# The samples' attention over cached values in fp32r, high and low probabilities side by side

**Profile.** The page is one execution under the profiler, slowest core; times in us unless marked ns, Lnnn a source line. Parts: engine busy times, 40 slices in busy tenths (PEclk is TensorE's granted clock), DMA queues, the critical chain, the costliest instruction groups (busy, mean ns, idle before and its releaser), DMA issues.

```text
span 949.5 us, 13601 instructions; the slowest of 8 cores (941.9 to 949.5 us)
## 1 busy us (share of the span) xinstructions
PE 914.5 (96%) x5538; PEld 688.2 (72%) x5538; DVE 597.2 (63%) x619; ACT 544.7 (57%) x689; POOL 86.2 (9%) x132
## 2 busy tenths in 40 slices
PE   4999999999999999999999999999999999999896
PEld 4678988989898888888879756666666666655553
DVE  5874743453333243345252479999898898887886
ACT  4845733333323333334242469898887888868774
POOL 0000000000011100100101002220100101012111
PEclk9999999999999999999999999999999999999998
DMA  8699777579995247265565897999999999999993
GB/s 258 220 277 238 209 211 212 156 218 236 203 246 179 92 153 233 112 218 191 175 215 184 254 330 249 344 341 344 334 337 343 347 335 337 348 339 344 334 343 102
DMA packets 34195, 240.77 MB, mean 254 GB/s; under 512 B 5050, under 2 KB 5210, under 8 KB 8200
## 3 DMA queue, kind: packets, MB, share of 16 engines
q1 hardware_dynamic: 30692, 227.81, 76.1%
q0 software_dynamic: 3440, 12.08, 4.0%
HBM read 237.49 MB, written 19.12 MB: 270 GB/s over the span
## 4 chain that ended last, share of the span: by engine, by line
PE 78%; DMA 13%; DVE 5%; ACT 2%; SPq 1%; issue 1%; ACTq 0%; DVEq 0%
DMA w_raw<-in_w_up 7%; PE unit_a L500 5%; PE unit_b L500 5%; PE unit_b L501 5%; PE unit_a L501 5%; PE unit_a L502 5%; PE unit_b L502 5%; DMA w_raw<-in_w_down 3%; PE unit_a L479 3%; PE unit_a L480 3%; PE unit_a L481 3%; PE unit_b L479 3%; PE unit_b L480 3%; PE unit_b L481 3%; DMA w_raw<-in_w_own 2%; PE own L479 2%
## 5 line engine op out<-in xcount | busy, mean ns | idle before, releaser
L1306 DVE TENSOR_TENSOR w_low<-w_raw,w_high 128x1024 fp32r<-128x1024 f32 (+1 forms) x270 | 447.1, 1694 | 74.5 <-ACT w_high L966 74.3
L966 ACT ACTIVATE w_high<-w_raw 128x1024 fp32r<-128x1024 f32 (+1 forms) x270 | 376.8, 1433 | 197.6 <-PE unit_b L502 129.1
L500 PE MATMUL unit_a<-x_parts,w_high 128*128 128x260 f32 x400 | 114.7, 287 | 2.4 <-DVE w_low L1306 2.4
L500 PE MATMUL unit_b<-x_parts,w_high 128*128 128x258 f32 x400 | 115.5, 289 | 0.0
L501 PE MATMUL unit_a<-x_parts,w_high 128*128 128x260 f32 x400 | 113.6, 284 | 0.0
L501 PE MATMUL unit_b<-x_parts,w_high 128*128 128x258 f32 x400 | 113.6, 284 | 0.0
L502 PE MATMUL unit_a<-x_parts,w_low 128*128 128x260 f32 x400 | 113.0, 282 | 0.0
L502 PE MATMUL unit_b<-x_parts,w_low 128*128 128x258 f32 x400 | 112.3, 281 | 0.0
L1325 DVE TENSOR_TENSOR unit<-unit_b,inv_rms 128x258 f32<-128x258 f32 x27 | 11.5, 427 | 159.5 <-PE unit_b L502 159.4
L500 PEld LDWEIGHTS unit_a<-x_parts,w_high 128*128 128x128 f32 x400 | 75.6, 189 | 7.2 <-issue 5.9
L500 PEld LDWEIGHTS unit_b<-x_parts,w_high 128*128 128x128 f32 x400 | 75.2, 188 | 3.3 <-issue 3.2
(11 more groups left out here) (350 smaller groups left out, 1428.0 us busy)
## 6 DMA issues: line engine op xcount, KB each, us to landing
w_raw<-in_w_up SPq DMA_DIRECT2D x88, 1024.0 KB, 19.7
w_raw<-in_w_down SPq DMA_DIRECT2D x44, 1024.0 KB, 30.6
w_raw<-in_w_units SPq DMA_DIRECT2D x27, 1024.0 KB, 8.8
w_raw<-in_w_own SPq DMA_DIRECT2D x20, 1024.0 KB, 6.5
w_raw<-in_w_out SPq DMA_DIRECT2D x12, 1024.0 KB, 6.4
out_k_moved<-in_cache_k SPq DMA_DIRECT2D x14, 584.0 KB, 11.7
out_v_moved<-in_cache_v SPq DMA_DIRECT2D x14, 584.0 KB, 13.5
w_raw<-in_w_out_late SPq DMA_DIRECT2D x4, 1024.0 KB, 6.3
```

Source lines behind the costliest of these rows:

```text
L500: pe.matmul(out, WH[s][:, w], XH[:, k, t], start=k == 0, stop=False)
L966: act.activation(WH[part][:, n], RAW[slot][:, n], ACT.Copy).then_inc(hi_done, 2 // len(pieces(c)))
L1306: dve.tensor_tensor(WL[part][:, n], RAW[slot][:, n], WH[part][:, n].bitcast(F32), ALU.subtract).then_inc(lo_done, 2 // len(pieces(c)))
```

**Timings so far.**

| | us |
|---|---|
| median of 3 runs | 950.78 (950.09 to 951.25) |
| the profiled execution, its own time | 951.31 |
| its span, from the first to the last instruction, on core 7 | 949.5 |
| spans of the eight cores | 941.9 to 949.5 |
| TensorE busy on core 7 | 914.5 |
| VectorE busy | 597.2 |
| ScalarE busy | 544.7 |

**Task.**

```
s = q . k_cached * 128**-0.5 - slope * distance
o = sum over the three windows of softmax(s) . v_cached, weighted by their denominators
```

**Modification.** The product of the samples' probabilities with the cached values is no longer fp32 but three fp32r products, in two matmuls per block. ScalarE copies the cached values to `cache_v_high` (fp32r) and VectorE subtracts the rest into `cache_v_low`. The probabilities are divided by their sum before the turn (`norm_done`), and after it kept as high and low halves side by side, 8 columns per block. The high values are multiplied by all 8 columns, the low values by the 4 high ones. The result has 8 rows; the last matmul of `turn_mixed` adds the rows of high and low probabilities by a constant matrix (`sample_sums`) in place of a transpose. The own keys' part stays fp32, in a tile of its own. The loads of the convolution's constants move on POOL's queue from ahead of head 0 to behind the last head's product, since `cache_v_high` takes their place.

```diff
+    VL, _ = place("cache_v_low", [P, KB * HD], s, F32R)
     VO, s = place("cache_v", [P, KB * HD], s)
...
-    PTS, s = place("probs_sample_t", [P, KB + 1, NQ], s)
+    PTS, s = place("probs_sample_t", [P, KB, 2 * NQ], s, F32R)
+    PTO, s = place("probs_sample_own_t", [NT, NQ], s)
...
+    VH, r = place("cache_v_high", [P, KB * HD], o_q, F32R)
...
         def turn_probs(h):
-            pe.wait_ge(exp_done, 2 * h + 2)
+            pe.wait_ge(norm_done, h + 1)
+            pe.wait_ge(exp_done, 2 * h + 1)
...
-                pe.wait_ge(pt_read, 4 * h)
+                pe.wait_ge(pt_read, 3 * h)
+                pe.wait_ge(ps_low, h)
...
         def mix_values(h):
-            pe.wait_ge(v_old_in, 16 * (h + 1))
+            pe.wait_ge(vo_low, h + 1)
+            pe.wait_ge(ps_low, h + 1)
...
-            out = T1[0:NQ, 2 * P:3 * P]
+            out = T1[0:2 * NQ, 2 * P:3 * P]
             for j in range(KB):
-                pe.matmul(out, PTS[:, j, :], VO[:, j * HD:(j + 1) * HD], start=j == 0, stop=False)
-            pe.matmul(out, PTS[0:NT, KB, :], VTO[:, :], start=False, stop=True).then_inc(pv_done, 1)
+                v = slice(j * HD, (j + 1) * HD)
+                pe.matmul(out, PTS[:, j, :], VH[:, v], start=j == 0, stop=j == KB - 1, skip_group_check=True)
+                pe.matmul(out[0:NQ, :], PTS[:, j, 0:NQ], VL[:, v], start=False, stop=False, skip_group_check=True)
+            pe.matmul(out[0:NQ, :], PTO[:, :], VTO[:, :], start=False, stop=True, skip_group_check=True).then_inc(pv_done, 1)
...
         def turn_mixed(h):
-            turn(T1[:, 3 * P + PQ:3 * P + NT], MROW[0:NQ, 1, :], NQ).then_inc(m_turned, 1)
+            pe.matmul(T1[:, 3 * P + PQ:3 * P + NT], MROW[0:2 * NQ, 1, :], SUMS, start=True, stop=True, skip_group_check=True).then_inc(m_turned, 1)
...
         def probs_out(h):
...
-            act.activation(PTS[:, 0:KB, :], M1[:, first:first + KB * NQ].rearrange("p (b q) -> p b q", b=KB), ACT.Copy).then_inc(pt_read, 1)
-            act.activation(PTS[0:NT, KB, :], M1[0:NT, first + KB * NQ:first + (KB + 1) * NQ], ACT.Copy).then_inc(pt_read, 1)
+            act.activation(PTS[:, :, 0:NQ], M1[:, first:first + KB * NQ].rearrange("p (b q) -> p b q", b=KB), ACT.Copy).then_inc(ps_high, 1)
+            act.activation(PTO[:, :], M1[0:NT, first + KB * NQ:first + (KB + 1) * NQ], ACT.Copy).then_inc(pt_read, 1)
+
+        def values_high(h):
+            act.wait_ge(v_old_in, 16 * (h + 1))
+            if h:
+                act.wait_ge(pv_done, h)
+            act.activation(VH[:, :], VO[:, :], ACT.Copy).then_inc(vo_high, 1)
...
         def mixed_rows(h):
-            act.activation(MROW[0:NQ, 1, :], T1[0:NQ, 2 * P:3 * P], ACT.Copy, scale=SM[0:NQ, 29:30]).then_inc(mrow_done, 1)
+            act.activation(MROW[0:2 * NQ, 1, :], T1[0:2 * NQ, 2 * P:3 * P], ACT.Copy).then_inc(mrow_done, 1)
```

On ScalarE, in round h (1 to 7):

```diff
             if h >= 2:
                 mixed_high(h - 2)
+            values_high(h - 1)
             exps(h - 1)
```

On ScalarE, behind the rounds:

```diff
         for n in split_at(OUT_C - 1) + split_at(OUT_C):
             hi(n)
+        values_high(HEADS - 1)
         exps(HEADS - 1)
```

On VectorE, the end of `softmax_out` and two new functions:

```diff
             dve.reciprocal(SM[0:NQ, 29:30], SM[0:NQ, 28:29]).then_inc(inv_done, 1)
+            dve.wait_ge(inv_done, 2 * h + 2)
+            dve.tensor_scalar(PS[:, :], PS[:, :], SM[0:NQ, 29:30], None, ALU.mult).then_inc(norm_done, 1)
+
+        def values_low(h):
+            dve.wait_ge(vo_high, h + 1)
+            dve.tensor_tensor(VL[:, :], VO[:, :], VH[:, :].bitcast(F32), ALU.subtract).then_inc(vo_low, 1)
+
+        def probs_low(h):
+            first = (1 + NBLK) * PQ
+            dve.wait_ge(ps_high, h + 1)
+            dve.wait_ge(pt_read, 3 * (h + 1))
+            dve.tensor_tensor(PTS[:, :, NQ:2 * NQ], M1[:, first:first + KB * NQ].rearrange("p (b q) -> p b q", b=KB), PTS[:, :, 0:NQ].bitcast(F32), ALU.subtract).then_inc(ps_low, 1)
```

On VectorE, in round h:

```diff
             unit_out(12 + 2 * h, 0)
             softmax_out(h - 1)
             unit_out(12 + 2 * h, 1)
+            values_low(h - 1)
...
+            probs_low(h - 1)
             unit_out(13 + 2 * h, 0)
```

On VectorE, behind the rounds:

```diff
         softmax_out(HEADS - 2)
+        values_low(HEADS - 2)
+        probs_low(HEADS - 2)
...
         softmax_in(HEADS - 1)
+        values_low(HEADS - 1)
         for n in split_at(OUT_C - 1) + split_at(OUT_C):
             lo(n)
         softmax_out(HEADS - 1)
+        probs_low(HEADS - 1)
```

On POOL's queue:

```diff
-        pool.wait_ge(qt_done, 2)
-        alone()
-        for dst, name in ((WC[:, :, :], "w_conv"), (BC[:, :], "b_conv"), (CIN[:, :, :], "conv_in")):
-            pool.dma_start(dst, A[name]).then_inc(conv_in, 16)
         for h in range(HEADS):
...
+        pool.wait_ge(pv_done, HEADS)
+        alone()
+        for dst, name in ((WC[:, :, :], "w_conv"), (BC[:, :], "b_conv"), (CIN[:, :, :], "conv_in")):
+            pool.dma_start(dst, A[name]).then_inc(conv_in, 16)
         pool.wait_ge(chunk_done, OUT_C)
         pool.wait_ge(conv_in, 16 * 3)
```

More of the change, by code:

```diff
@@ L170 @@
 CONSTANTS = (("tri", 112), ("own_sums", 216), ("own_groups", 8), ("own_causal", 72), ("ident", 128), ("row_masks", 8),
-             ("g_ffn", 16), ("g_gla", 8))
+             ("g_ffn", 16), ("g_gla", 8), ("sample_sums", 8))
 class Order:
@@ L241, in build @@
     assert r <= o_q
+    VH, r = place("cache_v_high", [P, KB * HD], o_q, F32R)
+    assert r <= o
     WC, r = place("w_conv", [P, 3, 2 * FT], o_q)
@@ L314, in build @@
     IDENT, MASKS, GF, GG = NEWC[:, 0:128], NEWC[:, 128:136], NEWC[:, 136:152], NEWC[:, 152:160]
+    SUMS = NEWC[0:2 * NQ, 160:164]
     ET, o = place("decay_total", [P, GH, 2], o)
@@ L376, in build @@
     oms_done, osqrt_done = sem("oms_done"), sem("osqrt_done")
+    norm_done, vo_high, vo_low, ps_high, ps_low = [sem(n) for n in ("norm_done", "vo_high", "vo_low", "ps_high", "ps_low")]
     score_done, s_read, max_done, exp_done, inv_done = sem("score_done"), sem("s_read"), sem("max_done"), sem("exp_done"), sem("inv_done")
@@ L620, in mix_values @@
         def mix_values(h):
-            pe.wait_ge(pt_read, 4 * (h + 1))
+            pe.wait_ge(pt_read, 3 * (h + 1))
             pe.wait_ge(turn_read, 2 * (13 + h))
@@ L1829, in _constants @@
         "row_masks": masks, "tri": r[:, None] > r[None, :],
-        "ident": np.eye(P),
+        "ident": np.eye(P), "sample_sums": np.concatenate([np.eye(NQ)] * 2),
     }
```

**Predicted.** TensorE bounds up to 573 us, then the weight stream, whose resumption follows TensorE. TensorE's work -3.7, head 0 3.8 + 1.5, head 7 10.3 + 1.5 make +13.4 on 950.78: 964 us, range 953 to 976.

**Effect.** New time over old: 1.0137, so slower.

The changed kernel takes 964.05 us, the median of four runs (962.49 to 964.42); the kernel before, on the same chip, 951.0. The ratio is 1.0137 [1.0124, 1.015]: 13.0 us slower. Its profiled execution took 964.14 us with a span of 962.3; core 2 is its slowest core, as core 7 was of the profile before.

What follows compares the result with a forecast made beforehand.

Steps and rivals of the forecast that it cites:

- TensorE's path at full price: Before 573 us, every microsecond on TensorE's path shifts the weight stream's resumption and the end, so counts in full.
- rival (c): Stalls paid from TensorE's idle 6.9 us at 850 to 942, the DMA stream holding its schedule: 947 us; chance 0.05.
- The product: Samples' values' product: 14 narrow fp32r instructions at 0.065 us, 0.91 us a head, gaining 5.7 us over 8 heads.
- Rival (a): Values' product: narrow fp32r at fp32's rate, 983 us, chance 0.12; middle rate of 0.12 us each, 970, chance 0.14.
- The small prices on TensorE: Per head 0.15 us for the fp32-to-fp32r passage and 0.1 for the last fp32 turn; 2.0 us in all.
- Heads 1 to 6 at nothing: New ScalarE and VectorE work in these heads costs nothing; at most 2 us a head without cover.
- Head 0: Late values hold copy, exponentials and normalisation; TensorE turns the probabilities 3.8 us late, bounds nothing to 5.5.
- Head 7: Late values, then four weight halves ahead of the normalisation: TensorE stands 10.3 us, bounds 4.5 to 12.5.
- The clock: TensorE resumes at its lower clock behind each of the two stalls: 1.5 us each, 0 to 2.
- Rival (b): Values land in time: head 0 costs nothing, head 7 4.5 us plus the clock, 953 us; chance 0.06.
- The moved loads at nothing: Convolution constants' loads fall before the idle DMA time and cost nothing; 0.8 us if that room were gone.
- What would show it: Signs: product 0.9 us, TensorE gaps of 4 and 10 us, none in six heads, longer DMA idle at 573.

Runs made afterwards that it cites:

- experiment 6: Changed kernel with the values' copy and low-value subtraction moved behind the exponentials and normalisation in all eight heads: 1.0009 of the kernel before.
- experiment 9: Kernel of experiment 8 with TensorE's wait for low values and low probabilities moved behind the prompt's product: 0.9953 of the kernel before, 946.44 us.
- experiments 2: Changed kernel with the values' copy and low-value subtraction moved behind exponentials and normalisation in head 7 alone: 1.0067 of the kernel before.
- experiment 8: Kernel of experiment 6 without the normalisation ahead of the turn, the samples' queries doubled to 8 score rows: 0.9963 of the kernel before.
- experiments 3: Changed kernel with the values' copy and low-value subtraction moved behind exponentials and normalisation in heads 0 to 6 alone: 1.0073 of the kernel before.
- experiment 7: Kernel of experiment 6 with head 7's normalisation moved between the two pairs of weight halves on VectorE: 0.9969 of the kernel before.
- experiment 4: Kernel before with only the loads of w_conv, b_conv and conv_in moved behind the last head's product: 0.9997 of the kernel before.

**Why the prediction was right and where it was wrong.**

The prediction said 964 and the time is 964.05. The mechanism was right: two waits, behind the landings of heads 0 and 7, and the clock behind them. That the number is right to 0.1 us is luck, since four terms of the sum were off, in both directions, and cancel.

**TensorE's path at full price: right but for about 1 us.** In the two profiles the first matmul of the feed-forward is 13.3 us late in the mean of the cores, the last one over the down weights 11.9, and the mean span is 11.9 us longer; the slowest core's time grew by 13.0. Of the 1.4 us made good, 0.4 lie in the feed-forward's first matmuls: before, they ran at the lower clock on cores 1 and 7, 1.6 us on each, and after on none. Then the lag stays at 12.95 us up to the 1200th of the feed-forward's 1680 matmuls (822 us before) and falls to 11.9 by the 1400th (868 us), where TensorE had waited 0.75 us for split weights in the mean and now waits 0.01. So rival (c), by which the stream of weights absorbs shifts, has a core of truth of about 1 us. As a forecast of the whole it is refuted in both directions: in 6 the time follows the waits, and in experiment 9 the 4.4 us gained ahead of the feed-forward are 4.5 in the time.

**The product: mechanism right, size a little low.** The 14 narrow fp32r instructions take 0.81 us, 0.058 each, and not 0.91. The proportion from the 258-column row (0.060) was the better of the two candidates, the 0.065 of the turns the worse: the turns are fp32. Rival (a) is out in both forms: its prices were 3.25 and 1.68 us a head. The Trainium skill (TensorE: Matmul & The Clock Gate, "Back-to-back issue gap") gives about 81 ns for such a pair; the trace does not agree, with 58 ns for weight loads of 8 and 4 columns.

**The small prices on TensorE: one misplaced.** The passage from fp32 to fp32r was put at 0.15 us a head. It is not there: the first narrow instruction shows 0.06 like the rest. Instead the fp32 matmul behind them pays 0.09 (0.31 for 0.22 the pair). The matmul that adds the rows costs 0.16 more (a turn of 0.06 and a pair of 0.31, for 0.21 together), and not 0.1. Per head the sum is -0.81 + 0.09 + 0.16 = -0.56 us, 4.5 in all where 3.7 was forecast.

**Heads 1 to 6 at nothing: right.** No core shows a wait of TensorE there. The nearest to one is head 4 on core 2, where the values took 8.2 us to land and ScalarE's copy waited 0.7 us for them. The new work costs what the rows of before gave: 0.95 us for the copy (0.92), 1.08 for the low values (1.0), 0.71 for the normalisation (0.8).

**Head 0: right in kind, one instruction missed.** Core 7, on which the forecast was worked out, waits 4.75 us, not 3.8; the mean of the cores is 4.05. The step that failed is "0.92 for the copy, 2.0 for both exponentials ... = 303.2": it left out a table load. ScalarE's timeline before, core 7, and after, core 2:

```profile
...
286.83 1.28 ACT L1015 ACT_TABLE_LOAD   x1
289.08 0.72 ACT L1015 ACTIVATE probs<-probs,stats 66x512 f32<-66x512 f32 x1 [0.97 <-DVE stats L1345]
...
```

```profile
...
301.04 0.95 ACT L1019 ACTIVATE cache_v_high<-cache_v 128x896 fp32r<-128x896 f32 x1 [13.02 <-DMA cache_v<-in_v]
302.01 1.28 ACT L1034 ACT_TABLE_LOAD   x1
303.30 0.72 ACT L1034 ACTIVATE probs<-probs,stats 66x512 f32<-66x512 f32 x1
...
```

Before, the load of the exponential's table ran while ScalarE had nothing to do and nobody saw it; the exponential came 1 us after its end. It stands in the program ahead of the first exponential, and so now behind the copy, which waits 13.0 us for the landing. So 1.28 us went on the path. Landing to turn took 5.1 us in place of 3.9, on core 2 as on core 7. The Trainium skill (ScalarE: Activation LUTs, "What ACT_TABLE_LOAD costs") states 1283 ns for the load and 1380 ns of drain on top; the trace shows the first, and the exponential starts at 303.30, right at the load's end, with no such second part.

**Head 7: right in kind, the landing mis-sized.** Predicted 10.3 us, measured 8.1 on core 7 and 8.19 in the mean. The step that failed is "landed 10.3 us later": the values came 8.3 us after issue on core 7, 8.9 on core 2 and 8.4 in the mean. The price was one core's: before, head 7's landing took 8.3 to 10.8 us over the cores, 9.7 in the mean, and core 7, with 10.3, lay above it. From there to the turn it took 555.80 - 548.25 = 7.55 us, forecast as 552.6 - 545.0 = 7.6. The lower bound, "even with values in time this order costs 4.5", was not tried: experiments 2 and 6 measure 3.14 to 3.17 us on the cores, with the low values moved behind. With their 1.08 us ahead of the halves again my estimate is 4.2. A landing is not a property of the transfer: the cores of one execution spread by 1.6 us in head 7's wait, and two of experiment 8 had 11.2 and 11.3 us for its landing. Why it was 1.3 us quicker in the mean here than in the profile before stays open.

**The clock: mis-sized, too low.** 1.5 us were taken for each wait. Measured from the first turn of the probabilities to the first matmul of the values' product, the mean of the cores is 10.27 us in head 0 and 7.45 in head 7, where kernels at the full clock take 7.84 (experiments 3 and 6) and 4.98 (experiment 7): 2.4 and 2.5 us, 4.9 for 3.0. The cores range from 1.5 to 3.4 in head 0 and from 2.0 to 3.3 in head 7. On core 2, after head 7's wait, the twelve matmuls of the output projection take 5.33 us (557.46 to 562.79) and the prompt's product 1.49 (562.79 up to 564.27). Before, on core 7, these were 2.91 and 1.10:

```profile
...
543.34 0.61 PE unit_a L854 x2
...
546.25 0.22 PE turn L628 x2
...
547.35 1.62 PE turn L633 x14
...
```

My price was read from a stretch in which eight matmuls of the feed-forward were slow, and that stretch is slow on two of eight cores only. How long the clock stays low differs from wait to wait and from core to core: on core 2 it was 5 us after head 0's wait and 8 after head 7's.

**The sum anew,** in means of the cores: 4.05 + 2.4 + 8.2 + 2.5 - 4.5 = 12.7 us, with the 0.5 that the profile had lost ahead of head 0 13.2, against 13.3 at the start of the feed-forward. Forecast it was 3.8 + 1.5 + 10.3 + 1.5 - 3.7 = 13.4. The clock came out 1.9 too low, head 7 2.1 too high, TensorE's saving 0.8 too low, head 0 0.3 too low: they cancel.

**Rival (b), values in time,** was worked out at 953. The values did not come in time; experiment 6 takes the landing off the path by order instead, with the low values moved too, and lies near it: 1.0009, 951.9 us scaled to the first chip. **The moved loads at nothing: right** within 1 us, by experiment 4.

**What would show it.** The product at 0.9, two gaps of 4 and 10, six heads without one: borne out but for the sizes. ScalarE waits for the landing 13.0 us in head 0 (12 forecast) and 6.4 in head 7 (8 forecast). That the idle stretch of DMA would be longer by the shift was wrong: it moved as a whole, and the idleness that the waits add lies ahead of it (the share is 0.41 already in 559 to 562 us).

**What to carry to other kernels.**

Where an engine's faster operands need a conversion, ask which instruction of the converting engine waits for the data, and put all that does not need the data ahead of it: here one copy ahead of two exponentials, with its subtraction ahead of four halves of weights, cost 12.8 us in two heads (1.0144 - 1.0009, on one chip), where the faster matmul gave 4.5 in eight. A step that only scaled a result at the end may be late; moved ahead of a consumer it takes over everything queued before it, table loads and unrelated halves of weights among them. And a gap on TensorE can cost its length and then the clock, 2.2 us behind a wait of 3.2 and 2.5 behind one of 8.2 in head 7: cutting that wait from 8.2 to 3.2 us gave back hardly any of the clock's part, and cutting it to 0.9 all. A price read on one core, of a landing or of the clock, wants a look at the other seven.

**What the runs showed of the hardware.**

- An fp32r matmul of 128 moving columns over 8 or 4 stationary columns takes 0.058 us in a row of 14, half of the 0.116 us of one of the two instructions of an fp32 matmul of the same columns; by columns in proportion to the 0.12 us at 258.
- The price of a change between fp32 and fp32r falls on some passages and not on others: 0.20 on the first fp32r matmul of a unit (128 stationary columns), none on the first narrow one (316.27, 0.06), 0.09 on the fp32 pair behind the narrow ones (0.31 for 0.22).
- After waits of 3.2, 5.4 and 8.7 us TensorE resumed at a granted clock of 0.50 to 0.52 (1.2 of 2.4 GHz), for 5 and 8 us after the two longer ones. After one of 2.1 us it fell too (0.54), after one of 2.0 on another core of the same execution it did not (1.00), and after 0.9 us it did on no core.
- The same transfer of 448 KB (head 7's values) landed 7.8 to 9.4 us after its issue on the eight cores of one execution of the changed kernel, and 8.3 to 10.8 on those of the kernel before.
- A table load of ScalarE takes 1.28 us. Before the change it ran while the engine had nothing else to do and cost nothing; behind a copy that waits for a landing it lay on the path with its whole length.
